# Attention: the next scores ahead of the low parts on VectorE, and a retention tile's transposes between the two heads' transposes on TensorE

### What is the reference?

```python
def _neighbourhood_attention(q, k, v, ctx_k, ctx_v, rpb):      # 512 latent tokens
    ...
        s_loc = jnp.einsum('bjqhd,bjlhd->bhjql', qr, kr).astype(jnp.float32) * scale + bias[None]
        s_ctx = jnp.einsum('bjqhd,bnhd->bhjqn', qr, ctx_k).astype(jnp.float32) * scale
        p = jax.nn.softmax(jnp.concatenate([s_loc, s_ctx], axis=-1), axis=-1)
        o = jnp.einsum('bhjql,bjlhd->bjqhd', p[..., :L].astype(vr.dtype), vr)
        o = o + jnp.einsum('bhjqn,bnhd->bjqhd', p[..., L:].astype(ctx_v.dtype), ctx_v)
...
def _latent_mixer(parts, lg_f, lg_b, rpb, ctx_k, ctx_v, s_f0, s_b0):
    ...
    ret, _, _ = _bi_retention(rq, rk, rv, rg, lg_f, lg_b, s_f0, s_b0)
    na = _neighbourhood_attention(nq, nk, nv, ctx_k, ctx_v, rpb)
    return jnp.concatenate([ret, na], axis=-1), None
...
    x = x + ga1 * _rmsnorm(mixed @ w_out, g_post_mix)
```

### What was edited?

On VectorE the low part of each retention tile moves one iteration later, behind the bias and maximum of the next unit. On TensorE the transposes of a retention tile move from the end of an iteration into the middle of `na_transposes`, between the transposes of the first and those of the second head. ScalarE's program is the same.

```diff
@@ VectorE @@
                 for i in range(NPU + 3):
                     if 1 <= i < NPU:
                         na_weigh(i, layer)
-                    if 1 <= i <= 4:
-                        mix_low((0, 1) if i == 1 else (i,), layer)
+                    if 2 <= i <= 5:
+                        mix_low((0, 1) if i == 2 else (i - 1,), layer)
                     if i == 5:
                         split_lo(31, layer)
@@ TensorE @@
             def na_transposes(u, layer):
                 for e in range(2):
+                    if e and u < 4:
+                        mix_transposes((0, 1) if u == 0 else (u + 1,), layer)
                     pe.wait_ge(na_e, at(na_e, layer, 2 * u + e + 1))
                     if u >= 1:
                         pe.wait_ge(na_p, at(na_p, layer, 2 * u - 1 + e))
@@
                         na_values(i - 2, layer)
-                    if 1 <= i <= 4:
-                        mix_transposes((0, 1) if i == 1 else (i,), layer)
                     if i >= 6 and i % 4 == 2:
                         na_outputs((i - 6) // 4, layer)
```

### What did one profiled run look like?

How to read it: one execution, slowest core, us unless ns; L and a number is a source line. 1 busy time by engine, 2 the same in 40 slices (tenths; PEclk the granted TensorE clock), 3 DMA queues, 4 the chain that set the end, 5 groups by cost and what they waited for, 6 DMA issues and landing times.

```text
span 1619.8 us, 28313 instructions
## 1 busy us (share of the span) xinstructions
PE 1579.7 (98%) x9688; PEld 1389.3 (86%) x9688; DVE 1281.1 (79%) x2255; ACT 794.9 (49%) x1483; POOL 380.1 (23%) x302
## 2 busy tenths in 40 slices
PE   8999998999999999999999999999999999999998
PEld 6788897788899999888878889967799999997886
DVE  7876586967999999966668566978689999998575
ACT  6432225638655565433373323274665565563333
POOL 0031042001455455200000400700035555541000
PEclk9999999999999999999999999999999999999999
DMA  9442365351122222454414414726313222235451
GB/s 369 130 129 97 92 220 162 91 166 53 62 81 91 78 89 79 150 162 157 150 39 143 137 53 141 259 95 151 72 44 98 80 84 84 90 91 169 130 182 65
DMA packets 65494, 195.04 MB, mean 120 GB/s; under 512 B 15361, under 2 KB 16769, under 8 KB 65153
## 3 DMA queue, kind: packets, MB, share of 16 engines
q1 hardware_dynamic: 50114, 175.54, 34.7%
q10 hardware_dynamic: 15296, 18.39, 3.5%
HBM read 187.05 MB, written 6.85 MB: 120 GB/s over the span
## 4 chain that ended last, share of the span: by engine, by line
PE 77%; DVE 12%; ACT 4%; issue 3%; DMA 1%; ACTq 0%; DVEq 0%; SPq 0%
PE bank L2083 13%; PE bank L2084 13%; PE bank L2085 13%; PE bank L2550 9%; PE bank L2552 9%; PE bank L2551 9%; DVE w_lo L1940 1%; DMA raw<-in_stream 1%; DVE w_lo L1353 1%; PE bank L2363 1%; DVE ada_sq L1364 1%; PE bank L2105 1%; ACT sp L1157 1%; PE bank L2350 1%; PE bank L2423 1%
## 5 line engine op out<-in xcount | busy, mean ns | idle before, releaser
L777 ACT ACTIVATE w_hi<-raw 128x1024 fp32r<-128x1024 f32 (+1 forms) x120 | 123.3, 1029 | 394.2 <-PE bank L2085 330.9
L1353 DVE TENSOR_TENSOR w_lo<-raw,w_hi 128x1024 fp32r<-128x1024 f32 (+1 forms) x128 | 157.0, 1232 | 167.1 <-ACT w_hi L777 166.9
L2083 PE MATMUL bank<-w_hi,aT_lo 128*128 128x512 f32 x560 | 226.4, 404 | 2.4 <-DVE aT_lo L1786 2.0
L2084 PE MATMUL bank<-w_lo,aT_hi 128*128 128x512 f32 x560 | 221.3, 395 | 0.0
L2085 PE MATMUL bank<-w_hi,aT_hi 128*128 128x512 f32 x560 | 220.9, 394 | 0.0
L2550 PE MATMUL bank<-aT_hi,w_lo 128*128 128x322 f32 x640 | 200.6, 313 | 7.8 <-DVE u L1951 4.6
L2551 PE MATMUL bank<-aT_lo,w_hi 128*128 128x322 f32 x640 | 200.0, 312 | 0.0
L2552 PE MATMUL bank<-aT_hi,w_hi 128*128 128x322 f32 x640 | 199.4, 312 | 0.0
L1251 ACT ACTIVATE w_hi<-raw 128x512 fp32r<-128x512 f32 x200 | 117.6, 626 | 94.4 <-POOL raw L660 94.4
L2083 PE MATMUL bank<-w_hi,m_lo 128*128 128x512 f32 x400 | 158.6, 397 | 2.3 <-DVE m_lo L1985 2.2
L2084 PE MATMUL bank<-w_lo,m_hi 128*128 128x512 f32 x400 | 157.3, 393 | 0.0
(11 more groups left out here) (275 smaller groups left out, 3820.9 us busy)
## 6 DMA issues: line engine op xcount, KB each, us to landing
raw<-in_stream SPq DMA_DIRECT2D x304, 512.0 KB, 3.6
lead<-in_lead SPq DMA_DIRECT2D x16, 512.0 KB, 11.1
bias<-in_bias ACTq DMA_DIRECT2D x8, 896.0 KB, 10.2
na_v<-vn ACTq DMA_DIRECT2D x2, 1280.0 KB, 5.6
x<-in_xs SPq DMA_DIRECT2D x4, 512.0 KB, 12.9
vt<-na_v ACTq DMA_DIRECT2D x16, 128.0 KB
gb_mix<-gates ACTq DMA_DIRECT2D x2, 1024.0 KB, 5.5
gb_ffn<-gates ACTq DMA_DIRECT2D x8, 256.0 KB, 4.5
```

What stands on the lines that cost most here:

```text
L777: act.activation(w_hi[:, g % 4, 0:n], raw[:, s % 4, 0:n], ACT.Copy).then_inc(hi_done, 1)
L1353: dve.tensor_tensor(w_lo[:, g % 4, 0:n], raw[:, s % 4, 0:n], w_hi[:, g % 4, 0:n].bitcast(F32), ALU.subtract).then_inc(raw_free[s % 4], 1)
L2083: pe.matmul(out, ll, rh, start=start, stop=False)
L2084: pe.matmul(out, lh, rl, start=False, stop=False)
```

### How fast was the old version?

| | |
|---|---|
| time, median of 3 runs | 1620.89 us (1619.62 to 1621.96) |
| the profiled execution's own time | 1621.61 us |
| span of its profile | 1619.8 us |
| busy: PE / DVE / ACT / POOL | 1579.7 (98%) / 1281.1 (79%) / 794.9 (49%) / 380.1 (23%) us |
| chain that ended last | PE 77%, DVE 12%, ACT 4%, issue 3% |
| granted TensorE clock | 0.996 |

### What happened to the run time?

Change in run time: +0.42%.

| | before | after |
|---|---|---|
| median of 15 runs | 1620.98 us (1619.12 to 1623.48) | 1628.04 us (1621.97 to 1635.91) |
| ratio, 95% interval | 1 | 1.0042 (1.0028 to 1.0057) |
| span of the profile | 1619.8 us | 1625.8 us |
| PE / DVE / ACT busy | 1579.7 / 1281.1 / 794.9 us | 1581.9 / 1279.9 / 795.1 us |

The account below looks back on a forecast made before the run. The prediction took a ring of waits across engines to pace the retention iterations: about 2.1 us late per layer, 4.1 us in two layers, less a little for slack, gave 1624.7 us, range 1621.8 to 1627.0 us.

Parts of the forecast that it names:

- the old ring: Retention iterations: weighing, ScalarE's high part, low part, next weighing; 3.61 us a turn, broken by letting VectorE weigh first.
- a new ring of about 4.4 us: Retention iterations: two weighings, low part, tile transposes, second head's transposes and values, scores; 0.8 us more a turn.
- The steps on the way: Retention stage: unit 2's weighing about 1.3 us earlier, next turn uses that up, units 4 and 5 0.75 and 1.5 late.
- nothing behind the stage makes it up: After the retention iterations VectorE is busy 19.60 of 20 us and TensorE 19.78, so the lost time stays.
- slack: A little taken off the two layers' 4.1 us loss before forecasting 1624.7 us.
- the low parts might land before TensorE reaches the tile transposes: Retention iterations: transposes fill TensorE's 0.40 us ScalarE wait, turn about 3.0 us, kernel about 1616 us; faster given 0.08.

### Why was the prediction right in its direction and too small in its size?

The main cause of the slowdown is a ring of waits that the two parts of the change close together; it costs about 4.2 us of the 6.8, and the rest goes with falls of TensorE's clock. VectorE's low part of a retention tile now follows the next unit's weighing, and on TensorE the next tile's transposes, which wait for that low part, now stand ahead of the second head's transposes, the values and the next scores, for which the next weighing waits. One turn, from the weighing of one unit to that of the next, takes 4.35 us where one took 3.61 us. With VectorE's part alone the kernel took 1616.70 us against 1621.12 (ratio 0.9975), with TensorE's part alone 1620.80 (0.9999): neither loses, only both together do.

- **That the old ring, in which VectorE waits for ScalarE's high part ahead of each low part, breaks.** Right. VectorE's 2.10 us wait for the high part is gone, and with VectorE's part alone a turn falls to 3.20 us.
- **That a new ring of about 4.4 us takes its place, 0.8 us a turn longer, and costs about 2.1 us a layer.** Right. The turn measured 4.35 us. In an execution of the changed kernel in which TensorE's clock stayed full, the stage (from unit 1's weighing to the end of unit 5's, and of the last low part where that now stands behind it) took 18.39 us in the first layer and 18.45 in the second, against 16.31 and 16.30 before, so 2.1 us a layer and 4.2 us in all; 4.1 us were forecast. The steps on the way came too: there unit 2's weighing started 1.37 us earlier (1.3 forecast), the next turn used that up, and units 4 and 5 started 0.71 and 1.46 us late (0.75 and 1.5 forecast).
- **That nothing behind the stage makes it up.** Right: between 300 and 320 us VectorE and TensorE are busy 19.60 and 19.78 of 20 us in both kernels. The 0.3 us that the forecast took off for slack had nothing to stand on.
- **That the low parts might land before TensorE reaches the tile transposes, and the turn fall to 3.0 us.** This did not happen: TensorE waited 2.0, 0.90 and 1.35 us for them in the first layer of the profiled run.
- **The step that failed: all terms of the sum were durations at TensorE's full clock, and what the new wait does to the clock was put at nothing without a reason.** The ring makes TensorE stand idle for 1.99 us in one piece in each layer, and behind that the granted clock stood at 0.52 over 3.3 us in the first layer and at 0.50 over 6.2 us in the second of the profiled execution. There the stage took 19.62 and 20.59 us, so 1.2 and 2.1 us more than at full clock. The forecast had no such term, and the measured 1628.04 us lies 1.0 us above its range. The trace of the kernel before could have given one: behind a wait of 2.28 us its clock had fallen, and twelve matmuls took 3.37 us that take 1.89 at full clock.

How far outside the range the time fell is in part chance: run again beside 30 runs of the kernel before, the same changed kernel had a median of 1626.35 us, inside the range, with runs from 1621.38 to 1633.85 us.

That the fall of the clock is a cost of its own was tried by filling the wait with transposes that nothing reads. The ring stayed, the clock stayed at 1.00 through the stage in the profiled execution, and the kernel took 1625.74 us, 0.25% (0.15 to 0.35) above before, in place of 0.42% (0.28 to 0.57). So of the 6.8 us about 4 are the ring, which the stage's 4.2 us at full clock bears out, and the rest, some 2 to 3 us, is the clock. The intervals of the two overlap, so the size of the clock term is rough. Its presence is shown by the clock itself: the mean granted clock of a run was on average 0.9953 and 0.9956 in the two series of the changed kernel, 0.9976 with the filling and 0.9978 before. The time went with it: without the filling, runs at a granted clock of 1.0 took 1622.0 to 1623.1 us, at 0.995 1626.9 to 1628.3 us, at 0.991 or less 1633.9 to 1635.9 us. By the averages of these runs that is 1.1 to 1.3 us for each 0.001, so by estimate some 2 to 3 us for the 0.002 that the filling gave back.

### What carries over to other kernels?

When an instruction that waits is moved forward in an engine's program, all that stands behind it inherits the wait; so add up the new ring over all engines, for each part of a change and for both together. Here, of two moves, one alone gains 0.25%, the other alone does nothing, and together they lose 0.42% (0.38% when run again). When a change opens a new wait on TensorE inside a stage that it paces, look in the trace of before for waits of that length and what the work behind them took, add a term for work at half clock with a chance, and widen the range on the slow side.

### What did the runs show of the hardware?

- In this stage TensorE's clock did not fall within the wait as the records show it, but 1.1 us (first layer) and 1.7 us (second) after work had begun again. The tile transposes and the second head's transposes behind the 1.99 us took 0.63 and 0.49 us, as in the run without a fall; the values behind them took 1.14 us in place of 0.81. It fell to half, and stayed there while TensorE was busy 3.30 of 3.30 us. In the kernel before, behind the 2.28 us wait at 437.76 us, the first matmul was slow already (0.63 us in place of 0.41).
- The same wait of 1.99 us brought a fall in one execution, in both layers, and none in another; of 12 waits of 2.25 to 2.35 us elsewhere in the six profiled executions 7 brought one; and with VectorE's part alone the clock fell to half behind waits of only 0.94 and 0.72 us. So the length of the one wait does not decide. The same program ran from 1621.4 to 1635.9 us, and its time went with the mean granted clock. The Trainium skill, "TensorE: Matmul & The Clock Gate", section "What's actually happening", says that the array's clock is a gate between two rates that follows recent activity, and that at its start the same kernel shows different lengths of slow work from run to run. The traces agree on the two rates, 1.00 and 0.50, and show the variation in the middle of the kernel: the stage was slow over 3.3 and 6.2 us in one execution and not at all in another. The page's section "HAM oscillation — how this bites in real kernels" tells of waits for DMA that send each following stretch of work to the lower rate; here it happened behind one wait in some executions and not in others.
